# RMSNorm sums taken chunk by chunk where the residual stream is produced

## The edit

The function that took all 8 squares and sums of a norm at once is split into begin, add and finish. An add (square and matmul) now stands right after the instruction that writes a chunk of `mT` or `xT`: in the output projection, the second pass of the FFN's output, the residual step before the FFN and the embedding loop. The result of the embedding loop serves the next layer's first norm and the key/value norm. The sums go to two other PSUM banks, `xT` gets a tag for each chunk, and the `xT` statistic goes to the buffer `eb`. Beside that, the recurrence writes its bf16 state `Sb` by a second VectorE instruction ahead of that for `S`, in place of ScalarE's copy after it.

```diff
-    def norm_to_h(self, n, goff):
-        rst, t_rst = self.rstd([(self.xT[:, c, 0:n], [self.t_xT]) for c in range(NCH)], n, self.onesD, self.t_onesD)
+    def stat_begin(self, bank):
+        return {"ps": self.psq[bank], "t": self.t_psq[bank], "c": 0}
+
+    def stat_add(self, st, ap, tl, n, last):
+        c = st["c"]
+        sq, t_sq = self.sq[self.sq_i]
+        self.sq_i ^= 1
+        if c % 2 == 0:
+            self.A(sq[:, 0:n], ap, AF.Square, tl, [t_sq])
+        else:
+            self.TT(sq[:, 0:n], ap, ap, ALU.mult, tl, [t_sq])
+        self.MM(st["ps"][:, 0:n], [(self.onesD[:], sq[:, 0:n])], [t_sq, self.t_onesD], [st["t"]],
+                start=(c == 0), stop=last)
+        st["c"] = c + 1
+
+    def stat_finish(self, st, n, key):
+        rst, t_rst = self.tf[key]
+        self.A(rst[:, 0:n], st["ps"][:, 0:n], AF.Ln, [st["t"]], [t_rst], bias=EPS)
+        self.A(rst[:, 0:n], rst[:, 0:n], AF.Exp, [t_rst], [t_rst], scale=-0.5)
+        return rst[:, 0:n], t_rst
+
+    def norm_to_h(self, n, goff, rst=None):
+        if rst is None:
+            st = self.stat_begin(2)
+            for c in range(NCH):
+                self.stat_add(st, self.xT[:, c, 0:n], [self.t_xTc[c]], n, c == NCH - 1)
+            rst = self.stat_finish(st, n, "eb")
+        rs, t_rs = rst
         for c in range(NCH):
-            self.STT(self.hT[:, c, 0:n], self.xT[:, c, 0:n], self.pcol(goff + c), rst, ALU.mult, ALU.mult,
-                     [self.t_xT, t_rst, self.t_ptr], [self.t_hT])
-
-    def resid_norm(self, n, goff):
-        rst, t_rst = self.rstd([(self.mT[:, c, 0:n], [self.t_mTc[c]]) for c in range(NCH)], n, self.onesD, self.t_onesD)
+            self.STT(self.hT[:, c, 0:n], self.xT[:, c, 0:n], self.pcol(goff + c), rs, ALU.mult, ALU.mult,
+                     [self.t_xTc[c], t_rs, self.t_ptr], [self.t_hT])
+
+    def resid_norm(self, n, goff, st_m, want_x_stats):
+        rs, t_rs = self.stat_finish(st_m, n, "rst")
+        st_x = self.stat_begin(2) if want_x_stats else None
         for c in range(NCH):
             tmp, t_tmp = self.tf["ocp" if c % 2 else "qs"]
-            self.STT(tmp[:, 0:n], self.mT[:, c, 0:n], self.pcol(goff + c), rst, ALU.mult, ALU.mult,
-                     [self.t_mTc[c], t_rst, self.t_ptr], [t_tmp])
-            self.TT(self.xT[:, c, 0:n], self.xT[:, c, 0:n], tmp[:, 0:n], ALU.add, [self.t_xT, t_tmp], [self.t_xT])
+            self.STT(tmp[:, 0:n], self.mT[:, c, 0:n], self.pcol(goff + c), rs, ALU.mult, ALU.mult,
+                     [self.t_mTc[c], t_rs, self.t_ptr], [t_tmp])
+            self.TT(self.xT[:, c, 0:n], self.xT[:, c, 0:n], tmp[:, 0:n], ALU.add, [self.t_xTc[c], t_tmp], [self.t_xTc[c]])
+            if want_x_stats:
+                self.stat_add(st_x, self.xT[:, c, 0:n], [self.t_xTc[c]], n, c == NCH - 1)
+        if want_x_stats:
+            return self.stat_finish(st_x, n, "eb")
+        return None
 
     def proj_to_m(self, n, name, l, src, t_src):
+        st = self.stat_begin(3)
         for c in range(8):
             wv, t_sl = self.wv(("sq", name, l, c))
             ps, t_ps = self.pw()
             self.MM(ps[:, 0:n], [(wv[:, k, :], src(k)) for k in range(NCH)], [t_sl] + t_src, [t_ps])
             self.CP("act", self.mT[:, c, 0:n], ps[:, 0:n], [t_ps], [self.t_mTc[c]])
+            self.stat_add(st, self.mT[:, c, 0:n], [self.t_mTc[c]], n, c == 7)
+        return st
...
+            xr = self.resid_norm(n, g0 + 8, st, True)
             self.ple_load(l, kind, si, t0, n)
-            self.norm_to_h(n, g0 + 16)
-            self.ffn(l, n)
-            self.resid_norm(n, g0 + 24)
-            if lastl and cfg.stop == "ffn":
-                break
-            self.ple(l, kind, si, t0, n)
+            self.norm_to_h(n, g0 + 16, xr)
+            st = self.ffn(l, n)
+            self.resid_norm(n, g0 + 24, st, False)
+            xr = self.ple(l, kind, si, t0, n)
             if l == NA - 1:
-                self.kv(kind, si, t0, n, kbase)
+                self.kv(kind, si, t0, n, kbase, xr)
...
                 ps, t_ps = self.pq()
                 self.MM(ps, [(kdtok[off:off + C, sub, :], vtok[off:off + C, sub, :])], [t_kdtok, t_vtok], [t_ps])
+                self.STT(self.Sb[:, l, h, :], self.S[:, l, h, :], eb[:, c * C + C - 1:c * C + C], ps, ALU.mult, ALU.add,
+                         [t_S, t_eb, t_ps], [t_Sb])
                 self.STT(self.S[:, l, h, :], self.S[:, l, h, :], eb[:, c * C + C - 1:c * C + C], ps, ALU.mult, ALU.add,
                          [t_S, t_eb, t_ps], [t_S])
-                self.CP("act", self.Sb[:, l, h, :], self.S[:, l, h, :], [t_S], [t_Sb])
...
                 else:
                     self.TT(self.mT[:, c, 0:n], self.mT[:, c, 0:n], ps[:, 0:n], ALU.add,
                             [self.t_mTc[c], t_ps], [self.t_mTc[c]])
+                    self.stat_add(st, self.mT[:, c, 0:n], [self.t_mTc[c]], n, c == 7)
+        return st
...
             self.A(sg[:, 0:n], psg[:, 0:n], AF.Sigmoid, [t_psg], [t_sg])
             self.TT(sg[:, 0:n], sg[:, 0:n], psp[:, 0:n], ALU.mult, [t_sg, t_psp], [t_sg])
-            self.TT(self.xT[:, c, 0:n], self.xT[:, c, 0:n], sg[:, 0:n], ALU.add, [self.t_xT, t_sg], [self.t_xT])
-
-    def kv(self, kind, si, t0, n, kbase):
-        self.norm_to_h(n, self.o_gkv)
+            self.TT(self.xT[:, c, 0:n], self.xT[:, c, 0:n], sg[:, 0:n], ALU.add, [self.t_xTc[c], t_sg], [self.t_xTc[c]])
+            self.stat_add(st, self.xT[:, c, 0:n], [self.t_xTc[c]], n, c == 7)
+        return self.stat_finish(st, n, "eb")
+
+    def kv(self, kind, si, t0, n, kbase, rst):
+        self.norm_to_h(n, self.o_gkv, rst)
```

More of the change, by code:

```diff
@@ L308, in build @@
         self.xT, self.t_xT = sb("xT", [128, NCH, TT_])
+        self.t_xTc = [Tl("xT%d" % i) for i in range(NCH)]
         self.hT, self.t_hT = sb("hT", [128, NCH, TT_], BF16)
@@ L614, in run_tile @@
         self.load_T(lambda sub, m: xsrc.ap()[si, t0 + sub * 128: t0 + sub * 128 + m, :], n,
-                    lambda c0, c1, col, m: self.xT[:, c0:c1, col:col + m], NCH, [self.t_xT])
+                    lambda c0, c1, col, m: self.xT[:, c0:c1, col:col + m], NCH, self.t_xTc)
+        xr = None
         for l in range(cfg.nlayers):
-            lastl = (l == cfg.nlayers - 1)
             g0 = self.o_gn + l * 32
-            self.norm_to_h(n, g0)
+            self.norm_to_h(n, g0, xr)
             if l < NA:
                 self.hgrn(l, n)
-                self.proj_to_m(n, "w_out_a", l, lambda k: self.aT[:, k, 0:n], self.t_aTc[0:8])
+                st = self.proj_to_m(n, "w_out_a", l, lambda k: self.aT[:, k, 0:n], self.t_aTc[0:8])
             else:
                 self.attn(l, kind, t0, n, kbase)
-                self.proj_to_m(n, "w_out_b", l - NA, lambda k: self.aT[:, k, 0:n], self.t_aTc[0:8])
-            self.resid_norm(n, g0 + 8)
-            if lastl and cfg.stop == "mixer":
-                break
+                st = self.proj_to_m(n, "w_out_b", l - NA, lambda k: self.aT[:, k, 0:n], self.t_aTc[0:8])
+            xr = self.resid_norm(n, g0 + 8, st, True)
             self.ple_load(l, kind, si, t0, n)
-            self.norm_to_h(n, g0 + 16)
-            self.ffn(l, n)
-            self.resid_norm(n, g0 + 24)
-            if lastl and cfg.stop == "ffn":
-                break
-            self.ple(l, kind, si, t0, n)
+            self.norm_to_h(n, g0 + 16, xr)
+            st = self.ffn(l, n)
+            self.resid_norm(n, g0 + 24, st, False)
+            xr = self.ple(l, kind, si, t0, n)
             if l == NA - 1:
-                self.kv(kind, si, t0, n, kbase)
+                self.kv(kind, si, t0, n, kbase, xr)
         ydst = self.y_p if kind == "p" else self.y_s
-        self.store_T(n, lambda c, col, m: self.xT[:, c, col:col + m], lambda c: [self.t_xT],
+        self.store_T(n, lambda c, col, m: self.xT[:, c, col:col + m], lambda c: [self.t_xTc[c]],
                      lambda sub, m: ydst.ap()[si, t0 + sub * 128:t0 + sub * 128 + m, :], "y")
@@ L784, in ple @@
         for c in range(NCH):
-            self.CP("act" if c % 2 else "dve", self.hT[:, c, 0:n], self.xT[:, c, 0:n], [self.t_xT], [self.t_hT])
+            self.CP("act" if c % 2 else "dve", self.hT[:, c, 0:n], self.xT[:, c, 0:n], [self.t_xTc[c]], [self.t_hT])
+        st = self.stat_begin(2)
         sg, t_sg = self.tf["enb"]
```

## The computation

```python
def rmsnorm(x, g):
    y = x * lax.rsqrt(jnp.mean(x * x, axis=-1, keepdims=True) + EPS)
    return y * g
...
for i in range(DEPTH):
    h = rmsnorm(x, g_norms[i, 0])
    m = hgrn2(h, ...) if i < N_A else diff_attention(h, k_all, v_all, ...)
    x = x + rmsnorm(m, g_norms[i, 1])
    h = rmsnorm(x, g_norms[i, 2])
    f = (silu(conv(h @ w_g)) * (h @ w_u)) @ w_ffn_out[i]
    x = x + rmsnorm(f, g_norms[i, 3])
    x = x + sigmoid(x @ w_ple_gate[i]) * (ple[i] @ w_ple[i])
    if i == N_A - 1:
        k, v = split(rmsnorm(x, g_kv) @ w_kv)
...
# inside hgrn2, per block: o = qt @ S + (causal qt kt') @ v;  S = exp(b_last) * S + kd' v
```

## Baseline

| | |
|---|---|
| time, median of 3 runs | 18983.35 us (18940.69 to 19023.49) |
| the profiled execution | 18922.47 us, span 18920.9 us |
| TensorE matmul busy | 11490.1 us (61%) |
| VectorE, ScalarE busy | 6767.3 us (36%), 7154.4 us (38%) |
| matmuls of the norms (`psw<-sq,onesD`) | 1224, 545.7 us |
| TensorE's wait for squares on ScalarE | 1656.8 us, 721 times |
| mean granted clock of that core | 0.702 |

### Its profile

The page is one execution under the profiler, slowest core; times in us unless marked ns, Lnnn a source line. Parts: engine busy times, 40 slices in busy tenths (PEclk is TensorE's granted clock), DMA queues, the critical chain, the costliest instruction groups (busy, mean ns, idle before and its releaser), DMA issues.

```text
span 18920.9 us, 189764 instructions; the slowest of 8 cores (18810.4 to 18920.9 us)
## 1 busy us (share of the span) xinstructions
PE 11490.1 (61%) x47285; PEld 4506.2 (24%) x47285; DVE 6767.3 (36%) x14468; ACT 7154.4 (38%) x13234; POOL 3463.2 (18%) x3892
## 2 busy tenths in 40 slices
PE   4666666765677755776556656666556655576422
PEld 1222222222222222222222222222222222222211
DVE  2334333343333333333333433344333333333212
ACT  3333333443334433444333333333334433355332
POOL 0121111111121111111111211211111112211233
PEclk7666666676677766777666766677768877788655
DMA  3665666554665455555555656755654566643999
GB/s 43 59 71 53 68 60 59 60 50 50 58 70 53 47 59 49 57 53 57 54 49 63 62 57 61 75 53 57 59 49 53 47 68 62 65 45 31 109 103 98
DMA packets 4099596, 1133.84 MB, mean 60 GB/s; under 512 B 4049300, under 2 KB 4078676, under 8 KB 4098548
## 3 DMA queue, kind: packets, MB, share of 16 engines
q0 software_dynamic: 4043520, 1019.46, 58.4%
q1 hardware_dynamic: 55028, 102.23, 1.6%
HBM read 2084.40 MB, written 56.24 MB: 113 GB/s over the span
## 4 chain that ended last, share of the span: by engine, by line
PE 35%; DVE 23%; ACT 20%; issue 13%; DMA 7%; DVEq 1%; ACTq 1%; POOL 0%; SPq 0%; POOLq 0%
PE psw L245 27%; DVE t_lf L222 6%; PE psq L242 5%; ACT L216 3%; ACT t_b L216 3%; ACT t_lf L216 3%; DVE hT L222 2%; ACT sq L216 2%; DMA wsl<-w_ple_gate 2%; DVE xT L219 2%; DVE S L222 2%; ACT Sb L233 2%; DMA wsl<-w_ffn_in 2%; ACT t_rst L216 2%; DVE t_qs L222 2%
## 5 line engine op out<-in xcount | busy, mean ns | idle before, releaser
L245 PE MATMUL psw<-hT,wsl 128*128 128x512 bf16 (+1 forms) x21888 | 5400.6, 410 | 2136.6 <-ACT hT L233 667.1
L245 PEld LDWEIGHTS psw<-hT,wsl 128*128 128x128 bf16 x21888 | 2163.3, 108 | 5312.0 <-issue 4595.4
L245 PE MATMUL psw<-aT,wsl 128*128 128x512 bf16 (+1 forms) x8640 | 2095.2, 411 | 772.9 <-DVE aT L219 313.0
L480 POOL DMA_DIRECT2D wsl<-w_ffn_in x1584 | 1384.6, 875 | 3197.2 <-PE psw L245 3176.9
L245 PEld LDWEIGHTS psw<-aT,wsl 128*128 128x128 bf16 x8640 | 866.0, 109 | 2001.6 <-issue 1684.1
L222 DVE SCALAR_TENSOR_TENSOR t_lf<-t_s,ptr,t_lf 128x512 f32<-128x512 f32 (+1 forms) x1584 | 1102.5, 696 | 326.8 <-ACT t_lf L216 232.1
L216 ACT ACT_TABLE_LOAD x721 | 925.0, 1283 | 712.8 <-PE psw L245 610.7
L480 POOL DMA_DIRECT2D wsl<-w_in_a x576 | 503.6, 877 | 3739.3 <-PE psw L245 3714.9
L245 PE MATMUL psw<-sq,onesD 128*128 128x512 bf16 (+1 forms) x1224 | 545.7, 489 | 793.7 <-ACT sq L216 655.6
L233 ACT COPY mT<-psw 128x512 f32<-128x512 f32 (+1 forms) x720 | 390.0, 542 | 1522.9 <-PE psw L245 1522.2
L216 ACT ACTIVATE t_b<-t_lf 128x512 f32<-128x512 f32 (+1 forms) x792 | 463.8, 586 | 1286.1 <-DVE t_lf L222 1285.7
(11 more groups left out here) (143 smaller groups left out, 15729.8 us busy)
## 6 DMA issues: line engine op xcount, KB each, us to landing
wsl<-w_ffn_in POOLq DMA_DIRECT2D x1584, 256.0 KB, 7.1
wsl<-w_ffn_out POOLq DMA_DIRECT2D x576, 352.0 KB, 7.6
wsl<-w_in_a POOLq DMA_DIRECT2D x576, 256.0 KB, 5.2
wsl<-w_ple_gate POOLq DMA_DIRECT2D x288, 256.0 KB, 5.0
wsl<-w_out_a POOLq DMA_DIRECT2D x144, 256.0 KB, 5.2
wsl<-w_kv POOLq DMA_DIRECT2D x144, 256.0 KB, 5.9
wsl<-w_q_b POOLq DMA_DIRECT2D x144, 256.0 KB, 5.5
wsl<-w_out_b POOLq DMA_DIRECT2D x144, 256.0 KB, 5.2
```

The costliest lines, as they stand in the source:

```text
L245: ins = e.matmul(out, lhsT=l, rhs=rh, start=(start and i == 0), stop=(stop and i == n - 1))
L480: self.P.dma("pool", lambda e: [e.dma_start(out=out, in_=src)], [], [t_sl], "w%d" % (i % NSLOT))
```

## Forecast, written ahead of the run

TensorE was taken to bound the kernel through its in-order execution. 800 us over 32 full layer passes less 590 returned, near +200, plus 200 for the clock, made +400: 19380 us, range 18980 to 19800.

## Timing with the edit

Run time went up by 4.3%.

The changed kernel takes 19704.47 us (median of 9 runs, 19600.89 to 19913.47) against 18946.92 us before (10 runs): 1.0432 times the time, 95% interval 1.0368 to 1.0496. Ratios with an interval leave out the runs in which the cores of one die lagged the other's by over 1% at a lower granted clock, so they are not the quotients of the medians (here 1.0400). Its profiled execution spans 19787.0 us on the slowest core, 866.1 us more than the 18920.9 us before.

What follows compares the result with a forecast made beforehand.

Steps and rivals of the forecast that it cites:

- Each projection chunk waits some 1.6 us and a sum of 0.3, 13 us in a pass: Projection: seven chunks each wait some 1.6 us plus a statistic matmul of about 0.3; 13 us paid, 8 net.
- The second FFN output pass is alike, 8 us net after the weights it waits for today: Second FFN output pass: sums inside the loop cost as in the projection, 8 us net after present weight waits.
- The embedding loop pays 22 us, less 5 of waits for weights: 17: Embedding loop: seven times 3.1 is 22 us, less 4.7 of tail and about 5 of w_ple_gate waits; 12 net.
- The granted clock adds 200 us over the kernel: Projection and embedding loop: first matmuls after each pause run at the lower clock level, +200 us.
- The tails give back 4.7 us three times and the residual step 3, 17 us in a pass: After the loops: tails shrink by about 4.7 us; residual step overlaps squares with adds, giving back about 3.
- The key/value norm returns some 50 us: Key/value norm: the change was to return some 50 us over the kernel.
- The recurrence gains 540 us: Recurrence: dropped cast and handover save about 0.45 of 1.15 us, 400 us over 896 waits; head ends 140 us.
- the 140 reckoned: Recurrence, each head's end: output copy no longer queues behind the last cast, 1 us for 144 heads, 140 us.
- The strongest way to the other side: Loops: weight waits cover most new pauses, clock holds, recurrence decides; about 18700 us; faster by over 0.5% given 0.14.

## Review

### Why the prediction had the sign right and the size too small

The prediction was 19380 us, about 400 more, with a range of 18980 to 19800; the time became 19704 us, 758 more. The main cause of the slower kernel is the place of the sums in TensorE's order. A sum that stands right behind its chunk waits for copy and square, and the next chunk's weight matmuls, which are ready, wait behind it. In a pass through a full layer TensorE stood still for 12.9, 13.6 and 21.7 us in the projection, the second FFN output pass and the embedding loop, where it had stood 0, 0 and 4.5: 1397 us more in 32 passes. With the sums issued one chunk later, and nothing else altered, the kernel took 17798 us against 18932 us of the kernel before beside it.

- *Each projection chunk waits some 1.6 us and a sum of 0.3, 13 us in a pass.* Nearly right. The waits in the trace were 1.54 us where ScalarE squares and up to 1.76 where VectorE does; pauses and seven sums of 0.263 us come to 14.7 us. The stage grew by 16.9 us, 2.2 of them through slower matmuls.
- *The second FFN output pass is alike, 8 us net after the weights it waits for today.* The deduction was wrong: this pass had no pause before, so there was no wait to set off. Pauses and sums cost 15.4 us, the stage 18.5, and 14.0 net of its tail.
- *The embedding loop pays 22 us, less 5 of waits for weights: 17.* Both were near: 21.7 us of pauses and 1.8 of sums, and the 4.5 us of pauses before vanished (the wait for the gate's weights fell from 182.0 to 17.4 us over the kernel), 19.0 in all. But the stage grew by 27.1 us, from 26.7 to 53.8.
- *The granted clock adds 200 us over the kernel.* This is the term that was mis-sized most. The slow intervals (0.35 to 0.6 us from one matmul to the next) rose from 31 to 111 in a pass, 60 of them in the embedding loop, whose granted clock fell from 0.80 to 0.67. At 0.427 us for a slow one against 0.263 (some fast ones take 0.216) that is, as an estimate, 79 x 0.164 = 13 us a pass, 416 us in 32 passes. Filling the pauses with matmuls that nobody reads, while the sums came as late as before, brought 32 slow intervals a pass and a median of 19341 us, 363 less.
- *The tails give back 4.7 us three times and the residual step 3, 17 us in a pass.* The traces show 14.5: 6.3 around the first residual step, 4.5 after the FFN, 3.6 after the embedding loop and 0.2 more. In the last layer nobody uses the embedding loop's sum, since the next tile takes its own: that layer pays in the loop and its tail moved only from 52.3 to 51.6 us.
- *The key/value norm returns some 50 us.* Not shown: its stage, the attention mixers, became 39 us shorter, but with the recurrence's part of the change alone, and so the old norm, it took 44 us more than before.
- *The recurrence gains 540 us.* It gained 631, in the changed kernel and alone (18288 us against 18932). The step from one 64-column chunk to the next went from 1.65 to 1.09 us: cast and handover were worth 0.55 us, not 0.45. TensorE's wait for the bf16 state fell from 1034 to 544 us, and that for the end of a head by 147 us, close to the 140 reckoned.
- *The strongest way to the other side, weight waits that cover the pauses and a clock that holds, at 18700 us.* Neither came: the weight waits covered 4.5 us in the embedding loop alone, and the clock did not hold.

The sum, as measured by the traces: the loops 2002 us (1397 more of pauses, some 180 of sums standing in them, the rest slower matmuls), the tails -464, the recurrence -631, the attention mixers with the key/value norm -39, together 868. Loops and tails had been forecast at 1000 us with the clock and came to 1538. Of the 538 missing, 216 are the clock; the others lie in all three loops alike, some 3 us in a pass each, by which the pauses and sums less the tails were larger than reckoned. The recurrence's 91 us above its forecast hid a part of this; that the errors partly cancel is luck.

The Trainium skill's page "TensorE: Matmul & The Clock Gate", section "Loop structure matters more than you think", draws the good loop with VectorE's copy out of PSUM beside the next matmuls and says of that copy that it "doesn't break PE warmth". The kernel before agrees, with 64 projection matmuls in 18.68 us beside seven copies of 0.59 us, here by ScalarE. The change shows the limit: once a matmul reads what follows from the copy and stands ahead of the next weights, the copy is in TensorE's own chain.

### What to carry to other kernels

On an engine that runs in order, spreading a reduction over the producing loop helped here only once its step was issued behind work that is already ready: one chunk later turned 4.3% slower into 6.2% faster, of which the recurrence's part alone gives 4.3. Look at a pause in a matmul loop twice, once for its length and once for the matmuls that come after it at the lower clock, if the granted clock falls there as it did in this embedding loop (0.80 to 0.67). And look who reads the result: a statistic of the last layer that nobody uses still holds the loop, which grew from 27.0 to 53.6 us in that layer.

### What was not expected of the hardware

More matmuls made the kernel faster: 98 useless ones in a pass, in pauses whose length the other engines set, took 363 us off the median. Over all passes the embedding loop's granted clock was 0.80 before the change, 0.67 after it and 0.80 again with six of these matmuls in each of its pauses. In the first tile the loop of the change shows where the clock went. The lines are a group of matmuls and the pause behind it as windows (bounds, length, busy time of each engine, granted clock, share of the DMA engines, GB/s):

```profile
637.49:640.09 2.60, 2.60 (x8) 0.92 (x7) 0.00 (x0) 0.00 (x0) 0.00 (x0) 0.50 0.72 48
641.08:643.94 2.86, 0.02 (x1) 0.03 (x1) 1.38 (x2) 0.97 (x2) 1.59 (x2) 0.92 0.24 24
```

Most of the group ran at the lower level (0.50, that is 1.2 GHz). The clock rose near the group's end, and the pause of 2.84 us, in which TensorE does nothing, had 0.92: the higher level fell largely on idle time. The whole loop had 0.73 there, and 0.91 with the six matmuls, which left 1.54 to 1.57 us idle in all pauses but the first.

The pauses do not always cost clock. In the second layer of the first tile the projection, with a pause of 1.5 to 1.8 us after every eight matmuls, had a granted clock of 0.95, and 0.87 when it ran unbroken before; over all passes it was 0.77 against 0.83. What decides between the two was not tried.
